# Samples' queries ahead of the prompt's, page slots beside the queries, scores over four output groups, and down products in halves

## What was changed

- Queries: one unit now holds all heads' 64 sample columns, and prompt units have 512 columns (17 units instead of 24; 9 instead of 12 for the memory queries). The slots begin after the samples' unit and two prompt units; the other 14 query units join the B part, which has 45 steps instead of 33.
- Slots 0 to 35 (not 0 to 19) go with the B part, 36 to 98 with the attention, the rest with the merge. The samples' memory pages move from pair 24 to pair 40. The K ring has three buffers instead of four.
- Scores: head h goes to output partitions 32*(h%4) and on, so that consecutive matmuls of a pair write four different groups of 32 partitions; the query weights, their 32 column copies (8 before), masks and readers follow that layout.
- MLP: the samples' tile of a down unit (64 tokens) is put out as two accumulations, even chunks to partitions 0 to 63 and odd ones to 64 to 127, of the same number of matmuls; the upper half is moved down and added once at the end. The wait for the last up unit is split over the three token groups.
- Front: the two memory tiles' norms leave the front and go beside the keys; the own and previous tiles' norms come closer together, and the convolution's units are dealt out anew.

```diff
-BSLOT, ASLOT = 20, 84
-NMP, MP0 = 8, 24
+BSLOT, ASLOT = 36, 99
+NMP, MP0 = 8, 40
 NPAIR = 4 * NSAMP * NPG // 8
 NJ = NPAIR + NMP
 NU = NPAIR // 4
 UPG = NPG // 2
 WC = 256
-RING = 4
+RING, KRING = 4, 3
...
+        F_TILES = {n: (4 + n,) if n < 5 else (2 * n - 1, 2 * n) for n in range(9)}
+        F_CONVS = {7: (0, 1), 9: (2, 3), 11: (4, 5), 14: (6, 7)}
         def pe_front():
-            for i in range(5):
+            for i in range(4):
                 pe_norm(i)
             for n in range(16):
                 pe_conv(n)
-                if 5 + n < NTILE:
-                    pe_norm(5 + n)
+                for i in F_TILES.get(n, ()):
+                    pe_norm(i)
...
-        H_MK, H_Q, H_QM, H_END = 40, 44, 68, 80
+        H_MK, H_Q, H_QM, H_END = 40, 44, 61, 70
...
+        def pe_head_samples(n, wts):
+            pe.wait_ge(s_hD, n - 2)
+            for h in range(4 * len(wts)):
+                for k in range(KD):
+                    i = pe.matmul(ps[n % 3][:, h * TS:(h + 1) * TS], lhsT=wts[h // 4][:, k, h % 4 * 128:(h % 4 + 1) * 128], rhs=hT[:, k, TP:NT],
+                                  start=(k == 0), stop=(k == KD - 1))
+            i.then_inc(s_hmm, 1)
...
+                if step in (4, 9):
+                    pe_norm(NX if step == 4 else NX + 1)
...
         def pe_queries():
             pe.wait_ge(s_vA, 34)
-            for n in range(H_Q, H_QM + 1):
-                if n < H_QM:
-                    if n == H_Q:
-                        pe.wait_ge(d_fw["Q0"], 16)
-                    if n == 56:
-                        pe.wait_ge(d_fw["Q1"], 16)
-                    pe_head(n, w3 if n < 56 else w4, (n - H_Q) // 3 % 4)
-                if n > H_Q:
-                    pe_head_sum(n - 1)
+            pe.wait_ge(d_fw["Q0"], 16)
+            pe.wait_ge(d_fw["Q1"], 16)
+            pe_head_samples(H_Q, (w3, w4))
+            pe_q_head(H_Q + 1)
+            pe_head_sum(H_Q)
+            pe_q_head(H_Q + 2)
+            pe_head_sum(H_Q + 1)
+        def pe_q_head(n):
+            pe_head(n, w3 if n < H_Q + 9 else w4, (n - H_Q - 1) // 2 % 4)
...
-        B_MATT, B_LN, B_END = 13, 22, 33
-        B_MEAN, B_SQ, B_SILU = (22, 24, 28), (23, 26, 30), (25, 27, 32)
+            dve.wait_ge(s_vD, 18)
+            dve_dec_prep()
+            dve_head(H_Q)
+            dve_dec_prep_q()
+            dve_head(H_Q + 1)
+        B_Q, B_MATT, B_END = H_Q + 3, 25, 45
...
         def pe_b_step(s):
-            n = H_QM + s
-            if n < H_END:
-                if n == H_QM:
-                    pe.wait_ge(d_fw["QM"], 16)
-                pe_head(n, w3, (n - H_QM) // 3)
-            if H_QM < n <= H_END:
+            n = B_Q + s
+            if n < H_QM:
+                pe_q_head(n)
+            elif n == H_QM:
+                pe.wait_ge(d_fw["QM"], 16)
+                pe_head_samples(n, (w3,))
+            elif n < H_END:
+                pe_head(n, w3, (n - H_QM - 1) // 2)
+            if n <= H_END:
                 pe_head_sum(n - 1)
             u = s - B_MATT
...
+        def dve_dec_prep_q():
             dve.wait_ge(s_qz, 1)
+            dve.wait_ge(s_hD, H_Q + 1)
             for h in range(NH):
-                dve.tensor_copy(out=Qz[:, :, h, 4 * h:4 * h + 4], in_=qT[:, h, TP:NT].rearrange("p (b t) -> p b t", t=4)).then_inc(s_qz, 1)
+                c = 16 * (h // 4)
+                z_ = Qz[:].rearrange("p (g s) h x -> p g s h x", s=4)
+                for s in range(4):
+                    q_ = qT[:, h, TP:NT].rearrange("p (g s t) -> p g s t", s=4, t=4)
+                    dve.tensor_copy(out=z_[:, :, s, h, c + 4 * s:c + 4 * s + 4], in_=q_[:, :, s, :]).then_inc(s_qz, 1)
...
         def pool_k_pair(J):
-            if J >= RING:
-                pool.wait_ge(s_dZ, J - RING + 1)
+            if J >= KRING:
+                pool.wait_ge(s_dZ, J - KRING + 1)
             for i in range(2):
-                t = Kst[J % RING][:, i, :]
+                t = Kst[J % KRING][:, i, :]
                 if is_mem(J):
                     b = 2 * (J - MP0) + i
-                    pool.dma_start(out=t, in_=cmk[b * 128:(b + 1) * 128, :]).then_inc(d_K[J % RING], 16)
+                    pool.dma_start(out=t, in_=cmk[b * 128:(b + 1) * 128, :]).then_inc(d_K[J % KRING], 16)
                 else:
                     c = pg_of(2 * j_of(J) + i)
                     pool.indirect_dma_start(out=t, out_offset=None, in_=poolk[:, :],
-                                            in_offset=bass.IndirectOffsetOnAxis(ap=idk[:, c:c + 1], axis=0)).then_inc(d_K[J % RING], 16)
+                                            in_offset=bass.IndirectOffsetOnAxis(ap=idk[:, c:c + 1], axis=0)).then_inc(d_K[J % KRING], 16)
         def pool_v_pair(J):
             if J >= RING:
                 pool.wait_ge(s_av, J - RING + 1)
+            elif J == RING - 1:
+                pool.wait_ge(s_hD, H_QM)
...
                     pool.wait_ge(s_v, 25)
                 if J < NJ:
                     pool_k_pair(J)
-                if J == RING - 1:
-                    pool.wait_ge(s_hmm, 56)
+                if J == 8:
+                    pool.wait_ge(s_hmm, H_Q + 9)
                     w_load(w3, w_f, 6, d_fw["QM"])
+                if J == VLAG:
                     pool.wait_ge(s_v, 34)
                 if VLAG <= J < NJ + VLAG:
                     pool_v_pair(J - VLAG)
...
+            if j == 0:
+                pe.wait_ge(s_nD, 1)
             if u >= 1 and s == 0:
                 pe.wait_ge(s_dE, u)
-            if u >= 1 and (s == 3 or j == MP0):
+            if j == MP0:
                 pe.wait_ge(s_dATe, u)
+            elif u >= 2 and s == 0:
+                pe.wait_ge(s_dATe, u - 1)
             b = 4 * (u // UPG) + s
             for h in range(NH):
-                k = pe.matmul(SB_[32 * s:32 * s + 32, 0:WC].rearrange("p (i c) -> p i c", i=2), lhsT=Qz[:, b, h, :], rhs=Kst[J % RING][:, :, h * 128:(h + 1) * 128],
-                              start=(h == 0), stop=(h == NH - 1), skip_group_check=True)
+                q0 = 32 * (h % 4)
+                k = pe.matmul(SB_[q0:q0 + 32, 0:WC].rearrange("p (i c) -> p i c", i=2), lhsT=Qz[:, b, h, :], rhs=Kst[J % KRING][:, :, h * 128:(h + 1) * 128],
+                              start=(s == 0 and h < 4), stop=(s == 3 and h >= 4), skip_group_check=True)
             k.then_inc(s_dZ, 1)
...
                         pe_2tr(LATE[u - 3])
-                pe.wait_ge(s_upD, 24 * e + 24)
                 for d in range(36 * e, 36 * e + 36):
+                    t = dn_tile(d)
+                    if d < 36 * e + 9 and t in (0, 4, 8):
+                        pe.wait_ge(s_upD, 24 * e + 22 + t // 4)
                     if d % 9 == 0:
                         wt = pe_wl(6 * e + 2 + d % 36 // 9)
                     if d >= 4:
                     if d == 0:
                         pe.wait_ge(s_2evA, 9)
                         pe.wait_ge(s_2evD, 9)
-                    pe_tm(ps[4 + d % 4], n_tile(d % 9), wt, 8, ffq, d % 9 * 128, s_dn)
+                    if t < 8:
+                        pe_tm(ps[4 + d % 4], 128, wt, 8, ffq, t * 128, s_dn)
+                    else:
+                        for k in range(8):
+                            c0 = k % 2 * TS
+                            i = pe.matmul(ps[4 + d % 4][c0:c0 + TS, :], lhsT=ffq[:, k, TP:NT], rhs=wt[:, k, :], start=(k < 2), stop=(k >= 6), skip_group_check=True)
+                        i.then_inc(s_dn, 1)
...
-                    cg, i = d % 36 // 9, d % 9
-                    r = n_tile(i)
-                    xs_ = x1[i][0:r, cg * 512:(cg + 1) * 512]
+                    cg, t = d % 36 // 9, dn_tile(d)
+                    xs_ = x1[t][:, cg * 512:(cg + 1) * 512]
                     dve.wait_ge(s_dn, d + 1)
+                    if d == 8:
+                        dve.wait_ge(s_xz, 1)
                     if d >= 36:
-                        dve.wait_ge(s_y, d - 35)
-                    dve.tensor_tensor(out=xs_, in0=ps[4 + d % 4][0:r, :], in1=xs_, op=ALU.add).then_inc(s_y, 1)
+                        dve.wait_ge(s_y, d - 27)
+                    dve.tensor_tensor(out=xs_, in0=ps[4 + d % 4][:, :], in1=xs_, op=ALU.add).then_inc(s_y, 1)
```

More of the change, by code:

```diff
@@ L176, in build_nc @@
         n_rows = lambda i: TS if i == 8 else 128
+        n_xt = lambda i: xt[i % 3] if i < NX else xt[i - NX + 1]
+        n_xn = lambda i: xn[i % 4] if i < NX else xn[3]
+        n_ms = lambda i, c: ms[i % 4][:, c:c + 1] if i < NX else sm[:, 2 * (i - NX) + c:2 * (i - NX) + c + 1]
+        n_pb = lambda i, half: psb[half] if i < NX else psb[5 + half]
         def n_src(i):
@@ L233, in dve_norm_ev @@
                 dve.wait_ge(s_ntr, 2 * i + 1 + half)
-                b_ = psb[half].rearrange("p (k t) -> p k t", k=8)[:, :, 0:r]
-                if i >= 17 and half:
+                b_ = n_pb(i, half).rearrange("p (k t) -> p k t", k=8)[:, :, 0:r]
+                if i >= NX and half:
                     dve.tensor_copy(out=hTm_last[:, t0:t0 + r], in_=b_[:, 7, :])
```

(118 more changed lines are left out.)

82 lines of the change are left out of this document (45 added, 37 removed).

## The program it belongs to

```python
h = rms_norm(x, g_mix); proj = h @ w_in
u_lin, u_gate, q_sb, k_sb, v_sb, q_mem, gate_logits = split(proj)
# A: u = u_lin*sigmoid(u_gate); causal depthwise conv (31 taps); layer norm; silu; pointwise projection
# B: stick-breaking attention, 8 heads of 128, q and k normalised, over past pages and new tokens
past_k = cache_sb_k[page_table]; past_v = cache_sb_v[page_table]
z = (q . k) * HEAD_DIM**-0.5 + b_sb
A = sigmoid(z) * prod over the later keys of (1 - sigmoid(z)); o = A @ v
# M: softmax cross-attention, 4 heads, over 256 memory tokens
merged = gate_A*y_conv + gate_B*y_sb + gate_M*y_mem
x = x + merged @ w_o
x = x + square(relu(rms_norm(x) @ w_up)) @ w_down
# also returned: new k, v, the convolution's state, the memory's keys and values
```

## Where the time went without the edit

| | us |
|---|---|
| median of three runs | 2963.26 (2956.6 to 2971.96) |
| the profiled execution's own time | 2965.12 |
| its span (slowest core, core 3) | 2964.1 |
| spans of cores 0 to 3 | 2931.7, 2950.1, 2931.2, 2964.1 |
| spans of cores 4 to 7 | 2872.8, 2884.3, 2874.4, 2882.6 |
| PE busy, of the span | 2554.6 (86%) |
| DVE, ACT, POOL busy | 1126.1, 685.1, 616.8 |
| chain that ended last: PE, issue, DVE, ACT, DMA | 72%, 11%, 5%, 4%, 4% |

### Profiler output for the unedited kernel

How to read it: one execution, slowest core, us unless ns; L and a number is a source line. 1 busy time by engine, 2 the same in 40 slices (tenths; PEclk the granted TensorE clock), 3 DMA queues, 4 the chain that set the end, 5 groups by cost and what they waited for, 6 DMA issues and landing times.

```text
span 2964.1 us, 45672 instructions; the slowest of 8 cores (2872.8 to 2964.1 us)
## 1 busy us (share of the span) xinstructions
PE 2554.6 (86%) x17222; PEld 1300.4 (44%) x17222; DVE 1126.1 (38%) x1633; ACT 685.1 (23%) x1325; POOL 616.8 (21%) x631
## 2 busy tenths in 40 slices
PE   4899898856765666888888999999999999999998
PEld 2544444423543444444444544444444444444443
DVE  3678731215865664212122222333232232322323
ACT  3644213445543443111111111120101001010010
POOL 0000010146665665444444200000000000000000
PEclk9999999977777776999999999999999999999999
DMA  9542461279998889999999887134242442424423
GB/s 230 168 96 74 87 141 43 37 122 168 168 154 127 136 132 161 173 167 166 158 165 167 140 156 207 30 71 77 42 95 50 78 76 42 98 47 79 76 43 134
DMA packets 109205, 339.53 MB, mean 115 GB/s; under 512 B 14464, under 2 KB 16000, under 8 KB 93440
## 3 DMA queue, kind: packets, MB, share of 16 engines
q0 software_dynamic: 92080, 278.96, 56.1%
q1 hardware_dynamic: 16912, 57.65, 5.6%
HBM read 593.20 MB, written 22.28 MB: 208 GB/s over the span
## 4 chain that ended last, share of the span: by engine, by line
PE 72%; issue 11%; DVE 5%; ACT 4%; DMA 4%; another core or an unknown queue 3%; ACTq 0%; DVEq 0%; SPq 0%
PE pb L118 22%; PE pb L125 22%; PE pb L1327 11%; PE pb L1325 4%; PE pb L1146 3%; DVE Xf L971 2%; DMA xt<-x_own 2%; PE pb L926 1%; PE pb L285 1%; PE pb L426 1%; PE pb L1176 1%; PE pb L935 1%; ACT ATf L951 1%; DMA acc_scr<-acs 1%
## 5 line engine op out<-in xcount | busy, mean ns | idle before, releaser
L125 PE MATMUL pb<-wo,ffq 128*128 128x512 bf16 (+1 forms) x2304 | 504.9, 379 | 13.0 <-DVE ffq L1653 13.0
L118 PE MATMUL pb<-mrg,wo 128*128 128x512 bf16 (+1 forms) x3072 | 475.3, 318 | 2.2 <-DVE ffq L1653 2.2
L1327 PE MATMUL pb<-hT,wm 128*128 128x512 bf16 (+1 forms) x2304 | 386.8, 321 | 15.9 <-issue 12.8
L1064 POOL DMA_INDIRECT Kst<-poolk,ptb x256 | 277.1, 1082 | 473.1 <-PE pb L1146 345.6
L125 PEld LDWEIGHTS pb<-wo,ffq 128*128 128x128 bf16 (+1 forms) x2304 | 223.4, 99 | 291.6 <-issue 37.2
L118 PEld LDWEIGHTS pb<-mrg,wo 128*128 128x128 bf16 x3072 | 231.2, 98 | 247.9 <-issue 7.6
L1662 DVE TENSOR_TENSOR x<-pb,x 128x512 f32<-128x512 f32 (+1 forms) x288 | 198.9, 691 | 316.2 <-PE pb L125 316.2
L1077 POOL DMA_INDIRECT Vst<-poolv,idx x256 | 275.2, 1075 | 152.9 <-issue 61.1
L1639 ACT ACTIVATE sqf<-pb 128x512 f32<-128x512 f32 (+1 forms) x192 | 84.2, 471 | 838.0 <-PE pb L118 836.7
L1327 PEld LDWEIGHTS pb<-hT,wm 128*128 128x128 bf16 x2304 | 178.5, 99 | 206.4 <-issue 32.3
L1352 DVE TENSOR_TENSOR sg<-pb,sg 128x512 f32<-128x512 f32 x96 | 66.4, 692 | 455.5 <-ACT sg L1343 354.1
(11 more groups left out here) (199 smaller groups left out, 2546.8 us busy)
## 6 DMA issues: line engine op xcount, KB each, us to landing
wm<-w_m POOLq DMA_DIRECT2D x16, 2048.0 KB
wo<-w_up POOLq DMA_DIRECT2D x16, 2048.0 KB, 13.9
wo<-w_dn POOLq DMA_DIRECT2D x32, 1024.0 KB, 8.5
w<-w_f POOLq DMA_DIRECT2D x7, 2048.0 KB, 17.5
xt<-x_own SPq DMA_DIRECT2D x8, 1024.0 KB, 20.2
xt<-x_prev SPq DMA_DIRECT2D x8, 1024.0 KB, 7.3
wo<-w_o POOLq DMA_DIRECT2D x4, 2048.0 KB, 19.9
x<-x_own SPq DMA_DIRECT2D x8, 1024.0 KB, 22.0
```

Source lines behind the costliest of these rows:

```text
L118: i = pe.matmul(bank[:, 0:n], lhsT=wt[:, k, mcol * 128:(mcol + 1) * 128], rhs=rhs_, start=(k == 0), stop=(k == KD - 1))
L125: i = pe.matmul(bank[0:r, :], lhsT=lhs_, rhs=wt[:, k, :], start=(k == 0), stop=(k == kc - 1))
L1064: pool.indirect_dma_start(out=t, out_offset=None, in_=poolk[:, :], in_offset=bass.IndirectOffsetOnAxis(ap=idk[:, c:c + 1], axis=0)).then_i ...
L1327: i = pe.matmul(bg[:, 0:n], lhsT=w[:, kb + kc + k, :], rhs=hT[:, k, t0:t0 + n], start=(k == 0), stop=(k == KD - 1))
```

## A guess before measuring

It took the page stream (DMA) to bound attention and merge, and PE the prompt's queries and everything from 1950 us on. Terms -18, 0, -50, -34 and -38 sum to -140; 27 given back makes 2850 us, range 2785 to 2925.

## On the chip

The edit saved 3.1% of the run time.

The changed kernel takes 2886.88 us (median of 6 executions) against 2959.93 us before. The ratio of the two is 0.969, with a 95% interval from 0.962 to 0.976.

A forecast was written before the change was run, and what follows sets the result against it.

The forecast's parts named there:

- Starting the slots earlier shortens the part before the attention by 18 us: Before the attention: 36 slots, nine with K pairs alone at about 3.5 us and 27 at about 6.5: about -18.
- The attention stays: In the prompt's attention: 63 slots for 64 and the clock still at 0.73, so about 0 us.
- The merge loses most of its idle time, 50 us: In the merge: 48 slots for 63, DMA no longer limits, most of PE's 65 us idle time goes: -50.
- Scores over four groups, 34 us: In the 48 slots where PE bounds: a pair's scores at about 0.3 us for 0.96, worth 0.7 each: -34.
- Down products in halves and the split wait, 38 us: In the MLP: samples' tile halves side by side save 28 us, the split wait most of 13.0: -38.
- 27 us given back for the ring, the norms and the overlap: Off the summed gain: 27 us for the shorter K ring, memory norms on busy DVE, split not always overlapping.
- The strongest way to the other side: Output groups don't overlap and three K buffers leave page-stream gaps, losing 80 us: 2985 us; chance of slower 0.07.

## Afterwards

### Why the prediction was right or wrong

The prediction was 2850 us, 113 us below the 2963 us it started from, with a range from 2785 to 2925. The measured median is 2886.88 us, 73 us below the kernel before. On a die whose cores agree the change was worth 81.5 us on the chip of this result (2878.5 to 2797.0) and 102.3 us on another; why the chips differ is open. So the direction held, the sum was too large, and several terms missed in both directions.

**Main cause.** In the kernel before, the gathered K and V pages of the samples keep the DMA engines full from the attention to the end of the merge (DMA share 1.07 and 1.01 on an undisturbed core), while beside the prompt's queries the share was 0.14. The change starts the pages there, about 85 us earlier, and leaves fewer of them to the merge. With the new order of queries, slots and norms, its three K buffers and its later transposes, but the old scores and the old MLP, the kernel was 47.9 us faster (2850.1 against 2898.0 us). Against a kernel that had nothing new but the three K buffers it was 58.9 us faster, and there PE's idle time in the merge fell from 74.2 to 33.6 us, 28.1 of them waits for pages. The second cause is the MLP, 37.2 us more when its new down products were added. The third is the scores over four output groups, about 17 us on top, estimated across two chips.

What is shown is the new order as a whole. That the earlier start of the pages is what pays in it is read from the stages and not tried alone. Two other parts are in the same 47.9 us: the norms moved out of the front (the values ended 7 us earlier), and the transposes of the samples' probabilities one slot later, with a relaxed wait, which took away another 13.4 us of PE's waits in the merge.

**Starting the slots earlier shortens the part before the attention by 18 us: wrong, the term had the wrong sign.** From the end of the values to the first attention product the kernel before took 238 us and the changed kernel 258 (means of four undisturbed cores). With the new order alone it was 264 us against 240 with three K buffers alone. The step that failed counted the first nine slots at 3.5 us each, because they carry K pairs alone, and left out PE's own work: these slots run beside the prompt's query products, and each adds a score. On an undisturbed core of the changed kernel the nine intervals between the first ten scores, from 467 to 519 us, took 52 us and not 31.5, and PE was busy all of the first 33 us. With the new order alone PE's busy time in this part was 207 us against 184, and its idle time 57 against 56: so the growth is work that came with the 16 slots. PE waited 26.2 us there for the layer norm's loads, but it had waited 23.0 us for them in the old order too. The waits for pages, 15.9 us, are new, and took the place of waits in the queries.

**The attention stays: wrong on this chip.** It took 408 us before and 421 after on undisturbed cores, 12.5 us more. On another chip the difference is smaller: 413 to 419 us with four output groups and four K buffers, 420 to 424 with three K buffers, 417 to 422 with the new order. The shorter ring is the likeliest reason, as the kernel with it took about 5 us more there than the one without; in the new order no run shows it. The clock, forecast to stay at 0.73, fell to 0.60 on the slowest core.

**The merge loses most of its idle time, 50 us: the size by luck, the reason half right.** The merge became shorter by 62 to 71 us, but only 24 of them were idle time on undisturbed cores of this chip (61.1 to 36.9 us). The step took a DMA share of 0.99 to mean that PE's idle time was waiting for pages. Of PE's waits there 32.7 us were for ACT's copies and 14.9 for pages on an undisturbed core. The other 46 us are PE's busy time: the work of 15 slots that moved ahead of the attention, which the sum didn't charge there, and the shorter scores, which the sum had as a term of their own. That the place of the slots matters less than their early start shows when 15 of them are dealt back from the attention to the merge: the merge grew from 556 to 641 us on core 0, the attention shrank from 420 to 356, and the whole kernel was 16.5 us slower.

**Scores over four groups, 34 us: the mechanism right, the size off by half.** Eight matmuls fell from 0.96 to 0.33 us, as forecast at 0.3. But on the kernel before, where pages bind, the four groups alone gave nothing (2900.8 against 2898.0 us), since PE then waited 46.9 us for pages in the merge. In the new order they gave about 17 us. The forecast counted all 48 slots of the merge; only 38 of them have a score, and 38 x 0.63 is 24 us.

**Down products in halves and the split wait, 38 us: right.** The stage lost 42 us: 29.3 of PE's busy time and 12.7 of its idle time. The whole kernel gained 37.2, as the end behind the last add grew by about 3.

**27 us given back for the ring, the norms and the overlap: luck.** Three K buffers alone cost the kernel before 11.0 us (2909.0 against 2898.0). The norms cost nothing, as the values ended earlier, and the halves overlapped as reckoned. What the 27 us in fact stood in for were the part before the attention and the attention itself, which came out at +20 and +12.5 us where -18 and 0 were forecast.

The strongest way to the other side needed output groups that don't overlap. They overlap, and the ring cost 11 us, not 80.

### What to carry to other kernels

When one engine's stream spans several stages, ask when it starts and when it ends before asking how its pieces are dealt out among the stages: moving 15 slots between two stages changed them by 64 and 85 us and the kernel by 16.5. Count the work that moves with the pieces: with the new order alone the merge lost 34 us of TensorE's busy time and the part before the attention gained 23. Read what an engine waits for before putting its idle time down to a full neighbour: with the DMA engines at 0.99, two thirds of the waits were for another engine. A faster TensorE step is worth something only in a stage that TensorE bounds, so the same edit gave 0 us before and about 17 us after the pages had been moved out of the merge. For matmuls with 32 or 64 output partitions, send consecutive ones to different groups of output partitions.

### What the runs showed of the hardware

The packed scores lower TensorE's clock, as a share of 2.4 GHz. Over the kernel, the median granted clock of die 0 fell from 0.947 to 0.909 with the four groups alone; in the attention on core 0 it was 0.62 with them and 0.78 in the kernel with three K buffers, where PE was busy 266.7 of 419 us and 279.7 of 424. On that core, in both kernels, the clock stood at either 1.2 or 2.4 GHz at any moment, so a mean between 0.5 and 1 is a mix of stretches at the two, and the stretches at 1.2 GHz grew. The Trainium skill, TensorE: Matmul & The Clock Gate, part 1, says that the throttled state is the default and that activity releases it. The traces agree in direction. No cost of the lower clock shows in that stage, where PE waited 73.9 us for pages and the samples' memory and 60.1 for ACT and DVE in the steps of the prompt's attention.

Two matmul streams of 64 output partitions ran 1.8 times as fast as one after the other, and four of 32 ran 2.9 times as fast; a weight load of 64 columns took 110 ns in the record where one of 128 took 98.
